# Making a gated recurrence's gates, logarithms and running sums inside the linear stages ahead of it

## The diff under test

The PSUM banks of z leave through two sigmoids (of z and of -z, the latter into a buffer `kk` that now lives from the first linear stage on) and those of g through silu. Forget gates, the clip, the logarithm and the running sums, now one scan for each 128 tokens of a head, in place in z, are issued by ScalarE and VectorE between the units of the linear stage of the merge gates. The recurrence stage begins with the subtractions of its levels and keeps neither sigmoids, logarithm, scan nor silu.

```diff
--- before.py
+++ after.py
@@ -330,21 +330,25 @@
             for b in range(3 if self.kind == "fm" else 0, self.nb):
                 self.block_out(eng, self.n - 1, (self.n - 1) % 2, b, copy)
 
-    def scalar(self, a, copy=None):
+    def scalar(self, a, copy=None, beside=None):
         def tile(t, p, first):
             for q in range(4):
                 if self.norm is None or (t, q) != (0, 0):
                     self.high(a, t, p, first, q)
                 self.blocks_behind(a, t, p, first, q, copy)
+                if beside is not None:
+                    beside(t * 4 + q)
         over_pairs(a, self.n, tile)
         self.last_blocks(a, copy)
 
-    def vector(self, v, copy=None):
+    def vector(self, v, copy=None, beside=None):
         def tile(t, p, first):
             for q in range(4):
                 if self.norm is None or (t, q) != (0, 0):
                     self.low(v, t, p, first, q)
                 self.blocks_behind(v, t, p, first, q, copy)
+                if beside is not None:
+                    beside(t * 4 + q)
         over_pairs(v, self.n, tile)
         self.last_blocks(v, copy)
 
@@ -556,21 +560,19 @@
             block.vector(lambda v: lin.vector(v, copy if on == "vector" else None))
 
 
-def hgrn_stage(nc, m, l, q, z, g, vtm, out, psum, io, sm):
+def hgrn_stage(nc, m, l, q, b, g, k, vtm, out, psum, io, sm):
 
 
 
 
     n2 = H * T
-    with ExitStack() as ctx, stage(nc, "masks_in", "dve_step", "sig_done", "f_ready", "log_done", "summed", "exp_in", "exp_done",
+    with ExitStack() as ctx, stage(nc, "masks_in", "dve_step", "exp_in", "exp_done",
                                    "mix_ready", "mm_done", "level_taken", "inter_ready", "inter_mm", "inter_copied",
-                                   "o_mm", "o_copied", "sq_done", "ss_mm", "root_in", "root_done", "inverse", "spread_mm", "silu_done") as s:
+                                   "o_mm", "o_copied", "sq_done", "ss_mm", "root_in", "root_done", "inverse", "spread_mm") as s:
         sb = lambda n, sh, dt=F32: ctx.enter_context(buffer(nc, n, sh, dt))
         masks = sb("masks", [P, len(LEVELS) + 1, P], I32)
-        lb, om = sb("lb", [P, H]), sb("om", [P, H])
         root = sb("root", [P, P])
-        sg, k, b, reset = sb("sg", [P, H, T]), sb("kk", [P, H, T]), sb("bb", [P, H, T]), sb("reset", [P, H, T])
-        dlt = [reset, sb("dlt", [P, H, T])]
+        dlt = [sb("dlt0", [P, H, T]), sb("dlt1", [P, H, T])]
         mix = [sb("mix0", [P, H, T]), sb("mix1", [P, H, T])]
         att = sb("att", [P, H, T])
         near = sb("near", [P, H, 2, P])
@@ -585,10 +587,6 @@
 
             @block.scalar
             def _(a):
-                a.activation(f2(sg), f2(z), ACT.Sigmoid).then_inc(s["sig_done"], 1)
-                a.activation(f2(k), f2(z), ACT.Sigmoid, scale=-1.0).then_inc(s["sig_done"], 1)
-                a.wait_ge(s["f_ready"], 1)
-                a.activation(f2(sg), f2(sg), ACT.Ln).then_inc(s["log_done"], 1)
                 for i in range(NL):
                     a.wait_ge(s["exp_in"], 2 * i + 2)
                     a.activation(f2(dlt[i % 2]), f2(dlt[i % 2]), ACT.Exp).then_inc(s["exp_done"], 1)
@@ -600,7 +598,6 @@
                     a.copy(near[:, h].rearrange("p c t -> p (c t)"), psum[:, 4 + h % 2, 0:2 * P]).then_inc(s["inter_copied"], 1)
                     a.wait_ge(s["inter_mm"], 2 * h + 2)
                     a.copy(far[:, h].rearrange("p c t -> p (c t)"), psum[:, 6 + h % 2, :]).then_inc(s["inter_copied"], 1)
-                a.activation(f2(g), f2(g), ACT.Silu).then_inc(s["silu_done"], 1)
                 for h in range(H):
                     a.wait_ge(s["o_mm"], h + 1)
                     a.mul(out[:, h, :], psum[:, h, :], float(P) ** -0.5).then_inc(s["o_copied"], 1)
@@ -611,7 +608,6 @@
 
             @block.gpsimd
             def _(pool):
-                pool.wait_ge(s["summed"], 1)
                 for i, half in enumerate(LEVELS):
                     bv = f2(b).rearrange("p (n w) -> p n w", w=2 * half)
                     dv = f2(dlt[i % 2]).rearrange("p (n w) -> p n w", w=2 * half)
@@ -627,18 +623,6 @@
             @block.vector
             def _(v):
                 st = Steps(v, s["dve_step"])
-                st.link(v.tensor_copy(lb[:].rearrange("p (a h) -> p a h", a=1), m.lb_all[:, bass.ds(l, 1), :]))
-                st.link(v.tensor_scalar(om[:], lb[:], -1.0, 1.0, ALU.mult, ALU.add))
-                st.link(v.memset(reset[:], 1.0))
-                st.link(v.memset(f2(reset)[:, 0:n2:P], 0.0))
-                v.wait_ge(s["sig_done"], 2)
-                for h in range(H):
-                    st.then(v.tensor_scalar(sg[:, h, :], sg[:, h, :], om[:, h:h + 1], lb[:, h:h + 1], ALU.mult, ALU.add))
-                    st.then(v.tensor_scalar(k[:, h, :], k[:, h, :], om[:, h:h + 1], None, ALU.mult))
-                st.settle()
-                v.tensor_scalar(f2(sg), f2(sg), 1e-6, 1.0, ALU.max, ALU.min).then_inc(s["f_ready"], 1)
-                v.wait_ge(s["log_done"], 1)
-                v.tensor_tensor_scan(f2(b), f2(reset), f2(sg), 0.0, ALU.mult, ALU.add).then_inc(s["summed"], 1)
                 st.link(v.memset(att[:], 0.0))
                 v.wait_ge(s["masks_in"], 16)
 
@@ -687,13 +671,11 @@
                     v.wait_ge(s["spread_mm"], h + 1)
                     st.then(v.tensor_tensor(out[:, h, :], out[:, h, :], psum[:, 4 + h, :], ALU.mult))
                 st.settle()
-                v.wait_ge(s["silu_done"], 1)
                 for h in range(H):
                     st.then(v.scalar_tensor_tensor(out[:, h, :], out[:, h, :], sm[:, c0 + h:c0 + h + 1], g[:, h, :], ALU.mult, ALU.mult))
 
             @block.tensor
             def _(pe):
-                pe.wait_ge(s["f_ready"], 1)
                 for i in range(NL + 1):
                     if i:
                         pe.wait_ge(s["mix_ready"], i)
@@ -1311,10 +1293,15 @@
                     v.tensor_tensor(out[:, b, :], out[:, b, :], y[:, b, :], ALU.mult).then_inc(s["out_done"], 1)
 
 
-def gates_stage(nc, weights, h, sm, rest, psum):
+def gates_stage(nc, m, l, weights, h, sm, z, k, rest, psum):
+
+
+
 
     c0 = COL["b_gate"][0]
-    with ExitStack() as ctx, stage(nc, *LINEAR_SEMS, "rested0", "rested1", weights=weights) as s:
+    with ExitStack() as ctx, stage(nc, *LINEAR_SEMS, "rested0", "rested1", "dve_step", "f_ready", "log_done", "summed", weights=weights) as s:
+        lb, om = (ctx.enter_context(buffer(nc, n, [P, H], F32)) for n in ("lb", "om"))
+        f2 = lambda t: t[:].rearrange("p h t -> p (h t)")
         held = [ctx.enter_context(buffer(nc, f"gates{i}", [P, 4, T], F32)) for i in range(2)]
         rested = (s["rested0"], s["rested1"])
         lin = Linear(nc, ctx, s, "fm", weights, h, 4, T, psum)
@@ -1335,8 +1322,38 @@
                 for p in range(2):
                     sp.wait_ge(rested[p], 16 * (weights.n // 2))
             block.tensor(lin.tensor)
-            block.scalar(lambda a: lin.scalar(a, copy))
-            block.vector(lin.vector)
+
+            @block.scalar
+            def _(a):
+                def logs(n):
+                    if n == 6:
+                        a.wait_ge(s["f_ready"], 1)
+                        a.activation(f2(z), f2(z), ACT.Ln).then_inc(s["log_done"], 1)
+                lin.scalar(a, copy, logs)
+
+            @block.vector
+            def _(v):
+                st = Steps(v, s["dve_step"])
+
+                def forget(n):
+                    if n == 1:
+                        st.link(v.tensor_copy(lb[:].rearrange("p (a h) -> p a h", a=1), m.lb_all[:, bass.ds(l, 1), :]))
+                        st.link(v.tensor_scalar(om[:], lb[:], -1.0, 1.0, ALU.mult, ALU.add))
+                    elif n == 2:
+                        for h in range(H):
+                            st.then(v.tensor_scalar(z[:, h, :], z[:, h, :], om[:, h:h + 1], lb[:, h:h + 1], ALU.mult, ALU.add))
+                    elif n == 3:
+                        for h in range(H):
+                            st.then(v.tensor_scalar(k[:, h, :], k[:, h, :], om[:, h:h + 1], None, ALU.mult))
+                        st.settle()
+                    elif n == 4:
+                        v.tensor_scalar(f2(z), f2(z), 1e-6, 1.0, ALU.max, ALU.min).then_inc(s["f_ready"], 1)
+                    elif 9 <= n < 13:
+                        v.wait_ge(s["log_done"], 1)
+                        for c in range(TB):
+                            x = z[:, n - 9, c * P:(c + 1) * P]
+                            v.tensor_tensor_scan(x, m.ones[:], x, 0.0, ALU.mult, ALU.add).then_inc(s["summed"], 1)
+                lin.vector(v, None, forget)
 
 
 @contextmanager
@@ -2221,17 +2238,27 @@
     part = lambda t, i: t[:, 4 * i:4 * i + 4, :]
     with buffer(nc, "fm", [P, 28, T], F32) as fm:
         with buffer(nc, "tm", [P, 2 * TB, W], F32) as tm:
+          with buffer(nc, "kk", [P, H, T], F32) as kk:
+            def fm_out(t, b, bank):
+                to = fm[:, t * 4 + b, :]
+                if t == 1:
```

(16 more changed lines are left out.)

## The program it belongs to

```python
def hgrn2(q, f_logit, inp, gate, lb, norm_g):          # 4 heads, chunks of the sequence, length 512
    z = f_logit
    f = lbf + (1.0 - lbf) * sigmoid(z)
    log_f = log(clip(f, 1e-6, 1.0))
    k = (1.0 - lbf) * sigmoid(-z)
    b = cumsum(log_f within a chunk)
    # att[t, s] = sum_k q[t] * exp(b[t] - b[s]) * k[s], causal;  o = att @ v + the state of earlier chunks
    ...
    o = o * rsqrt(mean(o * o) + EPS) * norm_g
    return o * silu(gate)

for l in range(2):
    proj = rmsnorm(x, norm_mix[l]) @ w_in[l]
    hg_q, hg_f, hg_i, hg_g, s5_u, rt_q, rt_k, rt_v, rt_g, gate_logits = split(proj)
    o_hg = hgrn2(hg_q, hg_f, hg_i, hg_g, lower_bounds[l], hgrn_norm[l])
    # s5(s5_u) and retention(rt_*) beside it; gates = sigmoid(gate_logits + b_gate);
    # merged by the gates, output projection, cross attention, PEER experts
```

## Where the time went without the edit

| what | value |
|---|---|
| median of 3 runs | 5094.56 us (5085.47 to 5105.86) |
| profiled execution | 5116.41 us, span 5114.7 us |
| TensorE matmul busy | 4700.7 us (92%) |
| VectorE busy | 2729.9 us (53%) |
| ScalarE busy | 1747.2 us (34%) |
| GpSimd busy | 478.7 us (9%) |
| mean granted clock of TensorE | 0.961 |

### Its profile

The page is one execution under the profiler, slowest core; times in us unless marked ns, Lnnn a source line. Parts: engine busy times, 40 slices in busy tenths (PEclk is TensorE's granted clock), DMA queues, the critical chain, the costliest instruction groups (busy, mean ns, idle before and its releaser), DMA issues. The chain is left out here.

```text
span 5114.7 us, 57498 instructions
## 1 busy us (share of the span) xinstructions
PE 4700.7 (92%) x23144; PEld 3955.0 (77%) x23144; DVE 2729.9 (53%) x4469; ACT 1747.2 (34%) x2141; POOL 478.7 (9%) x332
## 2 busy tenths in 40 slices
PE   5799689889999999999989977887999999999998
PEld 4577667667888888988978765675788888889997
DVE  6422544337975533787652145443698554256665
ACT  3322332323335543333332232322333555223333
POOL 0000210000300000222200011000021000012220
PEclk9899888989999999999999988999999999999999
DMA  4323023212446555777852211320244566578785
GB/s 174 154 83 131 22 78 134 95 58 71 143 142 206 205 197 193 259 248 252 286 192 99 99 70 68 116 107 32 79 146 143 190 206 209 176 238 264 253 265 188
DMA packets 339048, 801.64 MB, mean 157 GB/s; under 512 B 25441, under 2 KB 202465, under 8 KB 319841
## 3 DMA queue, kind: packets, MB, share of 16 engines
q1 hardware_dynamic: 316256, 730.79, 42.3%
q0 software_dynamic: 22528, 67.19, 3.9%
HBM read 633.17 MB, written 159.91 MB: 155 GB/s over the span
## 5 line engine op out<-in xcount | busy, mean ns | idle before, releaser
L1882 PE MATMUL psum<-al,vh 128*128 128x448 f32 x2048 | 757.2, 370 | 22.9 <-DVE al L2102 22.6
L1882 PE MATMUL psum<-ah,vl 128*128 128x448 f32 x2048 | 755.3, 369 | 0.0
L1882 PE MATMUL psum<-ah,vh 128*128 128x448 f32 x2048 | 755.1, 369 | 0.0
L1989 DVE TENSOR_TENSOR ul<-u,uh 128x1024 fp32r<-128x1024 f32 x256 | 364.5, 1425 | 613.1 <-ACT uh L1914 610.9
L306 DVE TENSOR_TENSOR w_lo<-w,w_hi 128x1024 fp32r<-128x1024 f32 x200 | 244.3, 1225 | 743.2 <-ACT w_hi L301 741.8
L1945 ACT CAST vh<-v 128x1024 fp32r<-128x1024 f32 x256 | 269.1, 1051 | 852.7 <-PE psum L1882 642.8
L2100 DVE TENSOR_TENSOR vl<-v,vh 128x1024 fp32r<-128x1024 f32 x256 | 313.8, 1226 | 419.7 <-ACT vh L1945 392.5
L1848 PE MATMUL psum<-h_lo,uh 128*128 128x512 f32 x2048 | 517.4, 395 | 13.8 <-DVE ul L1989 13.8
L1848 PE MATMUL psum<-h_hi,ul 128*128 128x512 f32 x2048 | 507.5, 390 | 0.0
L1848 PE MATMUL psum<-h_hi,uh 128*128 128x512 f32 x2048 | 505.8, 389 | 0.0
L1848 PEld LDWEIGHTS psum<-h_lo,uh 128*128 128x128 f32 x2048 | 380.9, 189 | 93.0 <-DVE ul L1989 16.3
(11 more groups left out here) (436 smaller groups left out, 6754.2 us busy)
## 6 DMA issues: line engine op xcount, KB each, us to landing
u<-in_peer_u SPq DMA_DIRECT2D x256, 512.0 KB, 3.8
v<-in_peer_v SPq DMA_DIRECT2D x256, 512.0 KB
gelu_of_dots<-ge SPq DMA_DIRECT2D x256, 256.0 KB, 2.1
gates_by_token<-held SPq DMA_DIRECT2D x28, 2048.0 KB, 7.5
act<-gelu_of_dots SPq DMA_DIRECT2D x64, 896.0 KB
gate<-gates_by_token SPq DMA_DIRECT2D x64, 896.0 KB
w<-in_w_fm SPq DMA_DIRECT2D x12, 2048.0 KB, 7.9
w<-in_w_gate SPq DMA_DIRECT2D x12, 2048.0 KB, 7.9
```

The costliest lines, as they stand in the source:

```text
L1882: mm = nc.tensor.matmul(psum[:, k, 0:N], w[p][:, k * P:(k + 1) * P], q[p][:], start=(n == 0 and x == 0), stop=(n == PK - 1 and x == 2))
L1989: v.tensor_tensor(fw(ul[r]), u[r][:], fw(uh[r]).bitcast(F32), ALU.subtract).then_inc(s["u_lo"], 1)
```

## On the chip

The edit hardly moved the run time (-0.49%).

The changed kernel took 5074.45 us (median of 7 runs, 5067.43 to 5078.82) against 5096.16 us for the kernel before (median of 7, 5085.47 to 5105.86). The ratio is 0.9951, 95% interval [0.9938, 0.9964]: a gain of 0.49%, between 0.36% and 0.62%. The forecast was 5066 us with a range of 5048 to 5082 us.

The account below looks back on a forecast made before the run. A serial chain across engines was taken to bound the recurrence stage's front, and TensorE the linear splits. Net 14 to 15 us a layer, 28 to 30 us for two: 5094.6 less 29 gives 5066 us, range 5048 to 5082.

Parts of the forecast that it names:

- The gain at the front: Front of the recurrence stage: removing the 15.06 us serial chain gains that a layer, less 0.3 to 1.5 us given back.
- The late silu: Silu beside TensorE's work in the mixer layer: its removal was counted as a gain of 0 to 1 us.
- Nothing added reaches the end: Stages of linear splits, TensorE-bound at 9.6 us a split: all added work fits into gaps and costs nothing.
- The forecast's other side: Linear-split stages: logarithm's table loads or doubled evacuations delay casts, TensorE waits; some 20 us a layer lost, 5107 us; slower: 0.03.
- The other added work: Stages of linear splits: scalings, four short scans a split and doubled sigmoid evacuations fit into the gaps, at no cost.
- Faster by over 0.5%: Whole kernel: chance 0.62 of this gain, 0.35 of staying within, 0.03 of slower; predicted gain 0.57%.

## Review

### Why the prediction was right in direction and 8 us too low

**The gain at the front: right.** The forecast was that scalings, clip, logarithm and running sum form a serial chain of 15.06 us between three engines at the start of the recurrence stage, and that 14 to 15 us a layer go with it once masks and first products have taken 0.3 to 1.5 us back. This is the main cause of the measured gain. The stage became 14.94 us shorter (107.13 to 92.19 us), and GpSimd starts 0.12 us into it instead of 15.08. The masks held the first mix up by 1.24 us, but by the first product of a level, 14.97 us earlier than before, that was made good. With the evacuation through sigmoids and silu alone, and the chain of VectorE, logarithm and scan left at the front, the stage became only 0.93 us shorter and the kernel took 5103.68 us beside 5097.1 us, ratio 1.0009 [0.9993, 1.0025]. So the gain is the chain's and not that of ScalarE's three large activations.

**The late silu: at its lower bound.** It was counted at 0 to 1 us; it is worth 0. The same run shows it: 0.97 us gained at the front (GpSimd starts 14.11 us into the stage instead of 15.08), 0.93 us over the whole stage.

**"Nothing added reaches the end": wrong.** The forecast put logarithm, scalings, scans and doubled evacuations at no cost, as they would fit into gaps of over 5 us a split (a split is one of the four units of a weight tile, with 24 matmuls). This is the step that failed. The gates' stage became 4.55 us longer a layer, 9.1 us for both, and a forecast of -29 us with it is -20 us; the medians moved by -21.7 us. Two causes stand behind it.

The larger one, 3.69 us a layer, was not looked for at all. Two small new buffers were allocated ahead of the large ones and pushed the weights' halves 64 bytes further against the activations that TensorE reads with them. Each of the gates' stage's 24 splits became 0.16 us longer (5.44 to 5.60 us). With 64 unused bytes put at that place in the old kernel, and nothing else changed, the stage took 134.21 us instead of 130.52; with the two buffers behind the large ones in the new kernel the split was back at 5.44 us. The matmul's median goes from 389 ns to 393 to 398 ns where the two operands lie 64 or 128 bytes apart modulo 256. The Trainium skill, page "TensorE: Matmul & The Clock Gate", section "Step-by-step: what each phase is for", says that TensorE has two independent SBUF read ports and that loading the next weights takes no read bandwidth from the running matmul. No run here shows whether the slower matmuls come from the two reads meeting or from something else; they show that the running matmul does depend on where the next weights lie, and by how much, and there the measurement decides.

The smaller one, 0.86 us a layer, was a mis-sized gap. The forecast multiplied 24 matmuls by their mean of 0.4 us and got a split of 9.6 us. The matmuls overlap: a split takes 5.44 us, and ScalarE is idle for 3.81 us of it. On ScalarE and VectorE evacuation, table load, logarithm, cast and low half stand in a row: 0.69 + 1.28 + 1.91 + 1.04 + 1.23 = 6.15 us, which is more than a split. TensorE then stood still for 0.60 us once, and two splits took 0.86 us longer. With a copy of the same size in the logarithm's place, which needs no table, the sum is 4.87 us and the delay was gone: 10.88 us for two splits. The Trainium skill, page "ScalarE: Activation LUTs", section "What ACT_TABLE_LOAD costs", gives about 1283 ns for the load and about 1380 ns of drain beside it. The trace agrees with the first, 1.28 us. It doesn't show the second: the evacuation ended at 457.62 us, the load began at 457.63 and the logarithm at 458.93. From start to start that is 2.00 us, and 0.59 us (456.14 to 456.73) with the copy in the logarithm's place.

The forecast's other side, that the logarithm's table load holds up a cast and TensorE waits, had the right mechanism for this smaller loss. It put it at some 20 us a layer; it was 0.86 us, one wait a layer.

**The other added work: right.** Doubled sigmoid evacuations, silu, scalings and scans cost nothing: the first linear stage took 150.58 us from first to last evacuation in both kernels, and without the logarithm's tables and with the buffers behind, the gates' stage took 130.53 us with all scalings and scans in it.

**The range and the chances.** The time lay in the range because the range had 16 us of room above the forecast and the loss was 9.1 us; the placement, its larger part, was in no step of the forecast, and that it was no larger is luck. Faster by over 0.5% was held likelier than not; the ratio says 0.49%, with an interval of 0.36 to 0.62% on both sides of that bound.

### What to carry to other kernels

Room between instructions of a pipelined engine is read from start to start in the timeline, never from count times mean duration: here the mean of 0.4 us overstated a split of 5.44 us as 9.6 us. A serial chain at the front of a stage is worth moving under a stage that TensorE bounds, but each ScalarE function with a table of its own brings a load that must fit between two casts. And a few small buffers allocated ahead of large ones, if they shift one of a matmul's operands by 64 or 128 bytes against the other, slowed every split of the stage by 3%: allocate them last, and compare the split's length in stages that the change leaves alone.

### What was not expected of the hardware

- Matmuls of 128x128 weights with 128x512 data took a median of 389 ns where the addresses of the two in a partition lay a multiple of 256 bytes apart, and 393 to 398 ns where 64 or 128 bytes remained (192 wasn't tried); a split of 24 went from 5.44 to 5.60 us. Moving both operands by 64 bytes together changed nothing, and matmuls that ran while ScalarE, VectorE and GpSimd were idle were as slow. Why the distance counts isn't shown by these runs. In the first linear stage of all kernels here the distance is 128 bytes and a split takes 5.58 us; that its small buffers cost it 0.14 us a split is suggested by this and wasn't tried.
- The same code between the mixer and the next layer took 1996.34 us in one profile and 1979.67 us in another, and of this 10.50 us lay in the 153 us of the retention and state-space stages, where the slower one was granted its lower level of TensorE's clock for 23.9 us on end while TensorE was busy. A difference of spans is no measure of a change of 20 us.
